# Two fixed experts instead of one, ten wide blocks instead of eight, and a new block order in a two-layer transformer with experts

### Which function is being tuned?

```python
def hier_moe(h, w_group, b_group, w_expert, b_expert, w_gate, w_up, w_down):
    ...
    top_v, top_i = lax.top_k(e_sel, MOE_TOP_K)              # 2 of 8 in the chosen group
    gates = g_w * jax.nn.softmax(top_v, axis=-1)
    eid = (g_idx[:, None] * MOE_EXPERTS_PER_GROUP + top_i).reshape(-1)
    ...
    def expert_block(args):                                  # 128 rows of one expert
        xb, e = args
        return (jax.nn.silu(xb @ w_gate[e]) * (xb @ w_up[e])) @ w_down[e]

    ys = lax.map(expert_block, (xs, block_e)).reshape(rows, h.shape[1])
    return jnp.zeros_like(h).at[row_tok].add(ys * row_w[:, None].astype(h.dtype))

# reference(), for each of 2 layers, after the attention:
        h = modulate(rmsnorm(x, norm_ffn[layer]), sh_f, sc_f)
        y = hier_moe(h.reshape(b * s, d), ...)               # w_gate, w_up 1024x512, w_down 512x1024 an expert
        x = x + g_f[:, None, :] * y.reshape(b, s, d)
```

### What was edited?

Experts 0 and 1 are now fixed, at ranks 0 and 1. Ten ranks have a wide block, so that 22 experts share 11 narrow blocks, 21 blocks in all. The order of the blocks was wide, narrow, narrow, wide, narrow, four times (W N N W N); it becomes two wide blocks, then wide and narrow in turn eight times, then three narrow ones (W W, W N eight times, N N N). The loader waits for the ranked ids where it first meets rank 2, where it met rank 8 before (the first narrow block came second).

```diff
-FIXED = 1
-WIDE = 8
+FIXED = 2
+WIDE = 10
 NB = WIDE + (E - WIDE) // 2
-COLS = [c for i in range(4) for c in (2 * i, WIDE + 3 * i, WIDE + 3 * i + 1, 2 * i + 1, WIDE + 3 * i + 2)]
+COLS = [0, 1] + [c for i in range(FIXED, WIDE) for c in (i, WIDE + i - FIXED)] + list(range(2 * WIDE - FIXED, NB))
...
                 m = AT["moe", l, 0]
-                expert, ranked = {}, False
+                expert = {}
                 for i, (p, kind, half) in enumerate(MOE_ORDER):
                     r = rank_of(p, half)
                     if r < FIXED:
                         expert[r] = r
                     elif kind == "g":
-                        if not ranked:
+                        if r == FIXED:
                             sp.wait_ge(*sm[l]["eid_ready"](1))
-                            ranked = True
                         expert[r] = sp.value_load(eid[0:1, r:r + 1], min_val=0, max_val=E - 1)
                     g, u, d = expert_weights(l, expert[r])
```

### Where does the old version spend its time?

The page is one execution under the profiler, slowest core; times in us unless marked ns, Lnnn a source line. Parts: engine busy times, 40 slices in busy tenths (PEclk is TensorE's granted clock), DMA queues, the critical chain, the costliest instruction groups (busy, mean ns, idle before and its releaser), DMA issues.

```text
span 2046.9 us, 16908 instructions
## 1 busy us (share of the span) xinstructions
PE 1748.3 (85%) x6442; PEld 811.8 (40%) x6442; DVE 541.4 (26%) x1169; ACT 418.6 (20%) x1021; POOL 108.8 (5%) x110
## 2 busy tenths in 40 slices
PE   2999997869988898989498999978679988988894
PEld 0545554453333333333244454543533333333331
DVE  1575562340110111001466122224311101111112
ACT  2323353121111111111310234330211111111110
POOL 0000001010000010000000000010000000000000
PEclk9999997969999999989698999977679999999997
DMA  9872523029999999999666021120179999999995
GB/s 337 303 253 81 194 85 125 0 69 407 410 410 408 407 388 409 392 393 405 228 205 205 0 83 42 58 70 1 42 305 409 410 410 409 399 407 401 382 408 204
DMA packets 188981, 539.98 MB, mean 264 GB/s; under 512 B 15444, under 2 KB 52805, under 8 KB 188894
## 3 DMA queue, kind: packets, MB, share of 16 engines
q1 hardware_dynamic: 153536, 492.85, 62.1%
q0 software_dynamic: 14784, 28.38, 3.8%
q10 hardware_dynamic: 20574, 17.59, 2.8%
HBM read 536.64 MB, written 27.29 MB: 276 GB/s over the span
## 4 chain that ended last, share of the span: by engine, by line
PE 66%; DMA 24%; DVE 6%; ACT 2%; issue 1%; ACTq 1%; SPq 0%; POOLq 0%; DVEq 0%
PE psum L1903 22%; DMA ring<-in_moe_w_up_dram 20%; PE psum L1720 8%; PE psum L1537 8%; PE psum L1934 7%; PE psum L1592 3%; PE psum L1690 2%; PE psum L1822 1%; DVE W L998 1%; PE psum L1885 1%; DMA V<-expert_rows 1%; PE psum L1838 1%; PE psum L1566 1%; PE psum L1703 1%; PE psum L1483 1%
## 5 line engine op out<-in xcount | busy, mean ns | idle before, releaser
L1903 PE MATMUL psum<-ring,V 128*64 128x512 f32 (+1 forms) x2048 | 599.1, 629 | 89.8 <-DMA ring<-in_moe_w_up_dram 73.7
L1903 PEld LDWEIGHTS psum<-ring,V 128*64 128x64 f32 (+1 forms) x2048 | 224.1, 158 | 435.1 <-issue 435.1
L1934 PE MATMUL psum<-ring,V 128*64 128x512 f32 (+1 forms) x1024 | 290.0, 597 | 9.8 <-issue 7.3
L893 ACT ACTIVATE V<-psum,modall,scls 128x128 f32<-128x128 f32 x320 | 120.5, 456 | 495.0 <-PE psum L1885 495.0
L1934 PEld LDWEIGHTS psum<-ring,V 128*64 128x64 f32 (+1 forms) x1024 | 99.4, 150 | 147.8 <-issue 147.8
L998 DVE SCALAR_TENSOR_TENSOR W<-ring,cact,W 128x512 f32<-128x512 f32 (+1 forms) x224 | 138.5, 618 | 7.7
L1393 DVE SCALAR_TENSOR_TENSOR HT<-psum,slot_gate,XN 128x512 f32<-128x512 f32 x80 | 60.1, 751 | 270.0 <-PE psum L1934 270.0
L1377 DVE TENSOR_TENSOR V<-V,psum 128x512 f32<-128x512 f32 x40 | 27.5, 689 | 391.1 <-PE psum L1903 391.1
L1537 PE MATMUL psum<-HT,ring 128*128 128x512 f32 x256 | 115.7, 597 | 0.0
L902 ACT ACTIVATE V<-psum 128x512 f32<-128x512 f32 x40 | 23.9, 597 | 382.6 <-PE psum L1903 382.6
L1383 DVE COPY V<-psum 128x512 f32<-128x512 f32 x40 | 27.6, 691 | 277.3 <-PE psum L1914 277.3
(11 more groups left out here) (258 smaller groups left out, 1460.4 us busy)
## 6 DMA issues: line engine op xcount, KB each, us to landing
ring<-in_moe_w_gate_dram SPq DMA_DIRECT2D x64, 2048.0 KB, 19.5
ring<-in_moe_w_up_dram SPq DMA_DIRECT2D x64, 2048.0 KB, 20.7
ring<-in_moe_w_down_dram SPq DMA_DIRECT2D x64, 2048.0 KB, 19.5
ring<-in_ada_w_dram SPq DMA_DIRECT2D x16, 2048.0 KB, 13.9
ring<-in_ada_w_dram ACTq DMA_DIRECT2D x16, 1024.0 KB, 5.4
ring<-in_a_w_qkv_dram SPq DMA_DIRECT2D x8, 1024.0 KB, 12.4
ring<-in_kv_ada_w_dram SPq DMA_DIRECT2D x4, 2048.0 KB, 15.3
V<-expert_rows SPq DMA_DIRECT2D x8, 1024.0 KB, 7.1
```

The lines of the kernel that those rows point to most:

```text
L893: ins = act.activation(V[:, 2 * D + b * D + k * P:2 * D + b * D + (k + 1) * P], bank[0][:, q * P:(q + 1) * P], ACT.Identity, bias=mod[:, 2 ...
L1903: ins = pe.matmul(bank[2 + 2 * i + b][half * w:(half + 1) * w, :], V[:, col:col + w], slot3(x)[:, k, :], start=(k == 0), stop=(k == KC - 1))
L1934: ins = pe.matmul(bank[6 + hf][half * w:(half + 1) * w, :], V[:, col:col + w], slot3(x, 4)[:, k, hf * HALF:(hf + 1) * HALF], start=(k == 0 ...
```

### How long did it take before?

| | before |
|---|---|
| median of 3 runs | 2043.73 us (2036.9 to 2048.82) |
| the profiled execution | 2048.82 us, span 2046.9 us |
| TensorE (PE) busy | 1748.3 us, 85% of the span |
| VectorE (DVE), ScalarE (ACT), GpSimd (POOL) busy | 541.4, 418.6, 108.8 us |
| granted TensorE clock, mean | 0.921 |
| HBM read, written | 536.64 MB, 27.29 MB |
| gate and up matmuls, L1903 (both layers) | 599.1 us busy, 89.8 us idle ahead of them |
| down matmuls, L1934 (both layers) | 290.0 us busy, 9.8 us idle ahead of them |
| a load of 2048 KB of expert weights | 19.5 to 20.7 us from issue to landing |
| chain that ended last | PE 66%, DMA 24%, DVE 6% |

### Faster or slower?

Run time went up by 0.91%.

The changed kernel takes 2060.26 us (median of four runs, 2052.88 to 2063.25) against 2040.97 us before (2036.9 to 2048.82): a ratio of 1.0091, 95% interval 1.0062 to 1.0119. It is slower, by 19.3 us in the medians. Its profiled execution took 2057.27 us, with a span of 2055.4 us.

A forecast was written before the change was run, and what follows sets the result against it. Weight transfers were taken to bound the expert stage. Per layer, 24 us lost against 15 saved, some 8 of gaps mostly closed and 2 at the end: about -2 us, 4 in all, so 2040 us, range 2020 to 2057.

The forecast's parts named there:

- The block more costs nothing: Expert stage: one block more a layer, 22.6 us of PE, fits in PE's idle time (about 475 us needed of some 515).
- The loss at the start: From the ids' arrival to about 540 us: weight queue waits for free slots, 24 us lost a layer.
- What loading ahead saves: When the ids come, five matrices are there instead of two: three more, 15.4 us saved a layer.
- Gaps closed by alternation: Expert stage: alternating wide and narrow blocks mostly closes the old order's small gaps, some 8 us a layer.
- The end of the layer: Last down pass, behind 7 us of another before the change, waits for its weights alone: 2 us less.
- The sum: All terms of the expert stage together: about -2 us a layer, 4 in all.
- The way to slower: Two-expert ring, little PE slack: slots free late throughout, 10 us more queue time lost a layer, 2060 us; slower: chance 0.23.

### Why was the prediction wrong, point by point?

**The cause.** The changed kernel took 2060.3 us against 2041.0 because the weight queue runs short at the start of each layer's expert stage and has no spare time later to make it up. In the first 79 us after the expert ids are known, layer 0 moved 20.8 MB where it moved 31.6 before; the 10.8 MB that are missing are 26.4 us of transfer at 409 GB/s; the three matrices loaded ahead give 15.4 us of that back, and 11 us a layer remain. Two things make the shortage. With five of six slots already full, one load can go out when the ids come, at 453.06 us, and the next only at 470.23 us, when the first gate pass has freed a slot. Then come wide blocks in a row, which free one slot for each pass of some 7 us, where a load of 2 MiB takes 5.1 us at 409 GB/s. With six wide blocks at the start instead of three the kernel took 2087.3 us; with two, and narrow ones behind them, 2051.7 us.

**The block more costs nothing: right.** The forecast was that TensorE's idle time would hold 22.6 us more a layer. With 21 blocks in an order that starts wide, narrow, narrow and keeps the queue full, the kernel took 2041.8 us, a ratio of 1.0009 (0.999 to 1.0028) to the kernel before. TensorE's idle time before gate, up and down fell by 23 us in the changed kernel, and the kernel became slower all the same, since the weights set the end.

**The loss at the start: right in kind, a little small.** The forecast was 24 us lost a layer against 15 saved, a net loss of 9. The windows give 26.4 and 25.8 us lost in the two layers against 15.4: 11.0 and 10.4.

**What loading ahead saves, forecast at 15 us a layer: it bought nothing in this order.** With one fixed expert instead of two, all 21 blocks in the changed order, the kernel took 2056.7 us, a ratio of 1.0084 (1.0056 to 1.0112) to the kernel before, where the changed kernel has 1.0091. The three loads fit in the time in which the changed kernel's queue stands still: without loading ahead, layer 0 moved 367 GB/s in the first 22 us and 333 in the next 57, with it 169 and 300. So the 15 us saved and most of the first idle stretch are one and the same time, and what remains as the loss is the run of wide blocks. Whether loading ahead pays in an order that keeps the queue full was not tried.

**Gaps closed by alternation, 8 us a layer: this is the step that failed.** The prediction took the old order's small gaps (394 GB/s late in the stage against 409 early) for something that alternating wide and narrow blocks would mostly close. Nothing was closed. From 79 to 500 us after the ids, the queues moved 402 and 403 GB/s in the two layers of the changed kernel, and 402 and 404 before. A kernel with 21 blocks that starts wide, narrow, narrow with a full queue and then alternates to the end moved 401 and 402 there, and took 2041.8 us, as long as the kernel before. The gaps lie at the wide blocks, in either order. In the changed kernel the rate falls to 263 GB/s at 760 to 766 us (windows: stretch, length; busy us (count) of TensorE, its weight loads, VectorE, ScalarE and GpSimd; clock, DMA share, GB/s):

```profile
754.00:760.00 6.00, 6.00 (x32) 2.23 (x32) 1.44 (x2) 2.93 (x8) 0.00 (x0) 1.00 1.02 402
760.00:766.00 6.00, 6.00 (x30) 2.01 (x28) 0.75 (x1) 0.08 (x1) 2.02 (x2) 1.00 0.77 263
766.00:772.00 6.00, 5.01 (x26) 1.83 (x24) 0.69 (x1) 0.60 (x1) 0.00 (x0) 1.00 1.03 402
```

TensorE is busy through the gap, with a narrow block's down behind a wide block's gate (739.76 us) and up (747.06 us), and the loads go out at the pace of those passes (SyncE's queue; x2 spans from the first issue to the second):

```profile
746.66 7.68 SPq L426 DMA_DIRECT2D ring<-in_moe_w_up_dram  x2
762.16 0.37 SPq L426 DMA_DIRECT2D ring<-in_moe_w_down_dram  x1
```

Up went out twice, 7.3 us apart, and the next load 8 us later: the same one slot for each pass as at the start. The kernel before has the same gap, 255 GB/s at 736 to 742 us, behind a wide block's gate (715.02 us) and up (722.32 us) and ahead of the end of a narrow block's down:

```profile
722.08 7.68 SPq L426 DMA_DIRECT2D ring<-in_moe_w_up_dram  x2
...
737.59 0.37 SPq L426 DMA_DIRECT2D ring<-in_moe_w_down_dram  x1
```

The prediction weighed a wide and a narrow block together, 45 us of TensorE against 49 of the queue, and that sum hides the passes in which the queue gets one slot at a time. No run took these gaps away, so that their cause is read from the rows and not tried.

**The end of the layer, 2 us saved.** The forecast was that the last down pass would wait for its weights alone. In layer 0 it did (2.44 us idle ahead of it, ended by its weights); in layer 1 it followed another down pass and waited 1.05 us for VectorE. No run isolates this term; the stages are 18.7 us longer where the bytes say 21 (layers together), which leaves some 3 us for all that lies behind the first 79 us.

**The sum.** The forecast was about -2 us a layer: 24 lost, less 15, 8 and 2, which makes -1. With 26 lost, 15 back and no gaps closed it is some +10 a layer, and the stages grew by 7.3 and 11.4 us. The way to slower that the prediction named, 2060 us, has the right time by another road, and so by luck: it had slots coming free late throughout the stage, and the shortage that was added lies in the first 79 us.

The Trainium skill, page "Perfetto Trace Analysis", section "Optimization Strategy", says that where the most-contended engine changes over time, interleaving the regimes may help. The runs agree: a run of wide blocks (TensorE the limit, 57.00 of 57 us busy) ahead of a run of narrow ones (weights the limit, 409 GB/s) took 2087.3 us with six wide ones at the start and seven narrow ones at the end, and 2041.8 us with the two interleaved from the first block on (and one fixed expert instead of two).

### What carries over to other kernels?

Where a transfer queue sets the end, count the time in which it has nothing to move, and count it first at the start of the stage; less idle time on another engine need not make the kernel faster (here 23 us less, and 19 us slower). When loading ahead, see that slots are left for the loads that follow: filling five of six slots before the work began only moved the idle time behind the fill. Try the blocks that free two slots a pass early: here six, three and two wide blocks at the start took 2087, 2060 and 2052 us, as a shortage early on was not made up by a queue that was busy nearly all the time from there on. Look for gaps pass by pass, as a sum over a pair of blocks does not show them.

### What did the runs show of the hardware that was not expected?

The extra block shows in HBM's counters and not in the bytes of the queue that gathers and scatters. All kernels with 21 blocks read 537.69 MB and wrote 28.34 MB where the kernel before has 536.64 and 27.29, that is 1.05 MB more each way, as much as 128 rows of 4 KB for each of the two layers; the gathers and scatters have 15360 packets instead of 14784 for the same 28.38 MB. Why the two counts differ is not shown. With the order that keeps the queue full it cost no time that the intervals show (ratio 1.0009). The queue's 409 GB/s lies above the share of about 358 GB/s a core that the Trainium skill gives on its page "HBM Reference", section "Specifications (TRN2)", which says there that a core streaming alone measures well above it, about 425 GB/s; with one core at work here the trace agrees, 409 GB/s lying between the two.
